# Delta-rule heads of the even mixing phase: one chunk of 128 tokens per tile, or two of 64

## The chip, the cores and the metric

The kernel runs on one core of a Trainium2 chip. The metric is the device time of one execution in microseconds (us). The engines are TensorE (PE in the rows, its weight loads PEld), VectorE (DVE), ScalarE (ACT), GpSimd (POOL) and SyncE (SP), which issues most transfers. Each takes its instructions in the order in which they were written, and they wait for one another by semaphores.

## The reference, cut to what matters

Two layers of a decoder trunk run on 2048 prompt tokens and 64 sample tokens. The even layer has retention heads and RWKV-7 heads side by side. The change touches the second kind, eight heads with a matrix state S of 64x64:

```python
def rwkv7_recurrence(r, log_decay, k, v, kk, a, S0):
    def step(S, inp):
        r_t, lw_t, k_t, v_t, kk_t, a_t = inp
        s_kk = jnp.einsum('bhvk,bhk->bhv', S, kk_t)
        S = (S * jnp.exp(lw_t)[:, :, None, :] - s_kk[..., None] * (kk_t * a_t)[:, :, None, :]
             + v_t[..., None] * k_t[:, :, None, :])
        return S, jnp.einsum('bhvk,bhk->bhv', S, r_t)
```

The projections that make r, k, v, the decays and a come before it; a group norm, a bonus term, gates and the output projection come behind it. The outputs are y and the final states.

## The kernel before

Four phases run one after the other: input projection of the even layer (names with `pe_`), even mixing (`me_`), input projection of the odd layer (`po_`), odd mixing (`mo_`). Only `mix_even_phase` is changed. A tile is 128 tokens; there are 16 prompt tiles and one tile with the 64 sample tokens (t = 16, `PT`).

Inside a tile the token loop is solved in chunk form. `factors` makes, per channel and token, key and receptance rows scaled by exponentials of the summed decays (`KR`) and their inverses (`BK`). `key_side`, `low_side` with `key_scores` and `receptance_scores` multiply them into score matrices of 128x128 per head: `IL` (the triangular system), `MG` (what acts on the values) and `G2T` (what acts on the solved rows). The inverse of the unit triangular system (`TF`) is built by doubling: `level_X` and `level_T` join blocks of 1, 2, 4, ... to blocks twice the size; a transposed copy and a masked copy on ScalarE and VectorE stand between them. The last level joins two blocks of 64, with `TB` as its helper. With the inverse at hand a tile takes this chain: `right_side` (state and values, bank A) -> copied by VectorE -> `solve` (bank B) -> `solved` scales it into `wv` -> `outputs_of_solved` and `state_of_solved` (banks C and D) -> `new_state`. The state passes once per tile.

The phase is software-pipelined. In one step of the loop (`for p, t, n, m, q in STEPS`) five neighbouring tiles are worked on: p = t-1 gets its output projection in eight pieces of six matmuls (`project`), t is solved, n = t+1 gets its inverse and scores, m = t+2 its decays, keys and factors, q = t+3 its low-rank inputs. The order on each engine is the order in which this loop writes the calls; the projection pieces stand between the parts whose results another engine has to copy. All eight PSUM banks are in use: A, B, C, D are shared in turn by scores, right side, outputs, transposes and sums, BX and BY belong to the levels and the low-rank input, BC to the projection.

At the end of a step `turn_mix` transposes the mixed rows of tile t into C and D; ScalarE rounds them into `mixT` and VectorE puts the remainder into `mixT_lo` (`split_mix`, L1215 in the rows). Only then may C and D be written again (`mixT_written0` for C, `mixT_written1` for D). On VectorE `split_mix` stands behind `lengths`, `inverse_roots`, `attention`, `mixed` and `low_products`.

A row's tile names are out<-in; `32*32`, `64*64`, `128*64` before the shape are the rows and columns of the array that the matmul uses. All f32 matmuls of this phase show two records each, so x16 is eight matmuls; the projection's show one. L1575 is `mm`, L1578 `turn`, L1215 the helper of all two-operand VectorE operations, L1055 that of all ScalarE ones, so a group is known by its tiles.

## Time and profile before

| | us |
|---|---|
| median of 3 runs (3108.75 to 3112.86) | 3109.13 |
| span of the profiled execution, its own time | 3114.7 |
| even mixing, steps t = 1 to 14 of it | 628.3 |
| TensorE busy over the span | 3014.0 |
| VectorE busy over the span | 1862.3 |
| ScalarE busy over the span | 1033.1 |
| GpSimd busy over the span | 504.7 |

No time is recorded for the profiled execution but its span, which is 5.6 us above the median. The even mixing phase lies between about 731 and 1575 us; its first turned mix starts at 840.75, and after it the full steps follow each other. Busy shares are means over the four phases and say little about one of them; the stretches in the rows below do.

### The profile page before, as it was taken

To read this page: it belongs to the slowest core of one execution; us is meant where nothing else is said; L and a number is where in the kernel's file an instruction comes from. 1 tells how busy PE (TensorE), PEld (TensorE's weight loads), DVE (VectorE), ACT (ScalarE), POOL (GpSimd) and SP (SyncE) were. 2 spreads that over 40 slices of the span, in tenths; PEclk is the share of its full clock that TensorE was granted. 3 is DMA by queue.
4 is the path that set the end of the run, shared out by engine and by line. 5 is a ranking of instruction groups with operands and counts; after the bars stand their busy time and mean duration, and the time that the engine had idled before them with its cause. 6 is when DMAs were issued, how large, how long until landed. Compare 5 with 4: busy or idle time off the path is not lost. (4 is left out here: it accounts for less than half of the span.)

```text
span 3114.7 us, 89589 instructions
## 1 busy us (share of the span) xinstructions
PE 3014.0 (97%) x38876; PEld 2738.6 (88%) x38876; DVE 1862.3 (60%) x3858; ACT 1033.1 (33%) x2337; POOL 504.7 (16%) x519
## 2 busy tenths in 40 slices
PE   9999999996999999999989999999996999999998
PEld 9999999996988888888779999999995788888876
DVE  5311223324777787777445156776665788888876
ACT  4211111113333444343157122222223344444441
POOL 0000000001333333333300000000001111111112
PEclk9999999998999999999899999999998999999999
DMA  4321212215233433333353221221214223333323
GB/s 167 97 74 60 74 61 77 70 47 180 73 102 114 126 120 109 115 125 105 112 184 115 68 70 63 77 77 62 77 47 156 84 84 97 97 97 97 97 96 130
DMA packets 222919, 302.22 MB, mean 97 GB/s; under 512 B 32184, under 2 KB 163520, under 8 KB 222528
## 3 DMA queue, kind: packets, MB, share of 16 engines
q1 hardware_dynamic: 213376, 266.54, 26.4%
q0 software_dynamic: 9152, 29.94, 3.0%
q8 instruction: 309, 5.06, 0.7%
q14 instruction: 82, 0.67, 0.1%
HBM read 200.70 MB, written 95.71 MB: 95 GB/s over the span
## 5 line engine op out<-in xcount | busy, mean ns | idle before, releaser
L363 DVE SCALAR_TENSOR_TENSOR po_stage<-po_work,po_cw,po_stage 128x424 f32<-128x424 f32 (+1 forms) x360 | 232.0, 644 | 27.6 <-issue 0.9
L482 PE MATMUL po_ps<-po_xnT_hi,po_w_hi 128*128 128x424 f32 x960 | 205.0, 355 | 0.0
L482 PE MATMUL po_ps<-po_xnT_hi,po_w_lo 128*128 128x424 f32 x960 | 204.4, 355 | 0.0
L482 PE MATMUL po_ps<-po_xnT_lo,po_w_hi 128*128 128x424 f32 x960 | 204.1, 354 | 0.0
L270 ACT ACTIVATE po_work<-po_ps 128x424 f32<-128x424 f32 (+1 forms) x120 | 61.7, 514 | 408.3 <-PE po_ps L482 408.3
L482 PEld LDWEIGHTS po_ps<-po_xnT_hi,po_w_hi 128*128 128x128 f32 x960 | 180.2, 188 | 5.2
L482 PEld LDWEIGHTS po_ps<-po_xnT_hi,po_w_lo 128*128 128x128 f32 x960 | 180.4, 188 | 4.5
L482 PEld LDWEIGHTS po_ps<-po_xnT_lo,po_w_hi 128*128 128x128 f32 x960 | 180.2, 188 | 4.6
L482 PE MATMUL pe_ps<-pe_w_hi,pe_xnT_hi 128*128 128x256 f32 x1088 | 154.1, 284 | 3.0 <-DVE pe_w_lo L382 2.3
L405 DVE TENSOR_SCALAR pe_stage<-pe_work,pe_cw 128x424 f32<-128x424 f32 (+1 forms) x65 | 28.2, 434 | 208.9 <-ACT pe_work L270 157.8
L482 PE MATMUL pe_ps<-pe_w_hi,pe_xnT_lo 128*128 128x256 f32 x1088 | 152.7, 283 | 0.0
L482 PE MATMUL pe_ps<-pe_w_lo,pe_xnT_hi 128*128 128x256 f32 x1088 | 152.7, 283 | 0.0
L482 PEld LDWEIGHTS pe_ps<-pe_w_hi,pe_xnT_hi 128*128 128x128 f32 x1088 | 140.0, 192 | 3.6 <-DVE pe_w_lo L382 2.8
L482 PEld LDWEIGHTS pe_ps<-pe_w_hi,pe_xnT_lo 128*128 128x128 f32 x1088 | 140.4, 192 | 0.0
L482 PEld LDWEIGHTS pe_ps<-pe_w_lo,pe_xnT_hi 128*128 128x128 f32 x1088 | 140.3, 192 | 0.0
L195 POOL DMA_DIRECT2D po_raw<-in_w_in_o x60 | 40.5, 679 | 609.4 <-DVE po_w_lo L382 608.6
L405 DVE TENSOR_SCALAR po_stage<-po_work,po_cw 128x424 f32<-128x424 f32 (+1 forms) x120 | 51.9, 432 | 144.0 <-ACT po_work L270 97.3
L195 POOL DMA_DIRECT2D pe_raw<-in_w_in_e x56 | 31.2, 558 | 578.4 <-DVE pe_w_lo L382 575.9
L270 ACT ACTIVATE pe_stage<-pe_ps 128x256 f32<-128x256 f32 x102 | 39.2, 385 | 255.4 <-PE pe_ps L482 255.3
L1575 PE MATMUL me_b<-me_w_hi,me_mixT 128*128 128x512 f32 x272 | 122.1, 449 | 1.3 <-DMA me_ring<-scratch_w_lo 0.9
L363 DVE SCALAR_TENSOR_TENSOR pe_stage<-pe_stage,pe_ps 128x256 f32<-128x256 f32 x68 | 28.6, 421 | 157.4 <-ACT pe_stage L270 157.4
L2861 PE MATMUL mo_b<-mo_w_hi,mo_mixT 128*128 128x512 f32 x272 | 118.7, 437 | 0.6
(463 smaller groups left out, 7237.1 us busy)
## 6 DMA issues: line engine op xcount, KB each, us to landing
me_ring<-scratch_w_lo SPq DMA_DIRECT2D x68, 512.0 KB, 3.8
mo_c<-scratch_ch_o SPq DMA_DIRECT2D x51, 512.0 KB, 3.5
scratch_ch_o<-po_stage SPq DMA_DIRECT2D x96, 212.0 KB, 1.9
scratch_tok_e<-pe_stage SPq DMA_DIRECT2D x136, 128.0 KB, 1.9
pe_raw<-in_w_in_e POOLq DMA_DIRECT2D x52, 256.0 KB, 3.8
me_xs<-scratch_ch_e SPq DMA_DIRECT2D x17, 768.0 KB, 6.3
po_raw<-in_w_in_o POOLq DMA_DIRECT2D x48, 256.0 KB, 3.8
scratch_ch_e<-pe_stage SPq DMA_DIRECT2D x52, 212.0 KB, 1.9
```

The costliest lines, as they stand in the source:

```text
L195: eng.dma_start(raw[r % RAW][:, :, 0:n], w_in[:, at:at + HK * n].rearrange("p (k n) -> p k n", k=HK)).then_inc(loaded(r)[0], 16)
L270: return nc.scalar.activation(o, i, f, **kw)
L363: return nc.vector.scalar_tensor_tensor(out=o, in0=a, scalar=s, in1=b, op0=op0, op1=op1)
L405: last = nc.vector.tensor_scalar(o, src, k, None, ALU.mult, ALU.bypass)
L482: last = nc.tensor.matmul(out, left.bitcast(F32R), right.bitcast(F32R), start=(i == 0 and k == 0), stop=(i == 2 and k == KD - 1))
L1575: return nc.tensor.matmul(o, l, r, start=start, stop=stop)
L2861: return nc.tensor.matmul(o, l, r, start=start, stop=stop)
```

## The change

A prompt tile is now two chunks of 64 tokens (`CK`), and the state is handed from the first to the second inside the tile. In each step:

- The decays are summed per chunk, and each chunk has its own middle and end factor (`emid`, `eend`, `fac` with a second index, three buffers of `fac`).
- All scores are made in 64x64 pieces on the diagonal (`with_own_chunk`): IL together with G2T by `key_scores`, both parts of MG by `key_side`. `receptance_scores` is gone. `IL`, `TF`, `MG` and `G2T` have 64 columns per head in place of 128. `TB` and the level of 64 are gone.
- `values_part` multiplies MG with the values for both chunks in 32 pieces, into A (right side) and C (outputs). The chunks of C are stored with their halves exchanged. `from_state` adds what comes from the state, once per chunk. `solve` and `state_of_chunk` run once per chunk. `outputs_of_solved` runs once, behind the second chunk.
- ScalarE copies the right sides and, new, the outputs (`outputs_of_values`), so that VectorE's `centre` reads SBUF.
- The calls are interleaved anew: chunk 0 is solved between pieces 0 and 1, chunk 1 between pieces 3 and 4; all eight pieces stand ahead of `level_T(n, 32)`.

```diff
+CK = 64
+            def values_part(t):
+                if t == PT:
+                    sample_state_products(t)
                 await_(pe, "o_copied", t)
-                await_(pe, "state_new", t - 1)
-                await_(pe, "mga_read", t)
-                await_(pe, "mgb_read", t)
-                for b in range(4):
-                    from_state(t, A_, b, 0)
-                    for h in (2 * b, 2 * b + 1):
-                        last_op = mm(A_[:, h * WN:(h + 1) * WN], MG[:, h, 0, :], tokV[t % 2][:, h, :], start=False, stop=h == H - 1)
-                last_op.then_inc(E["rhs_ready"], 1)
-
-            def outputs_of_values(t):
                 await_(pe, "mixT_written0", t - 1)
+                await_(pe, "mg_read", t)
+                await_(pe, "tok_written", t)
+                for h in range(H):
+                    cols = slice(h * WN, (h + 1) * WN)
+                    for w, bank in enumerate((A_, C_)):
+                        for c in range(2):
+                            at = rows_of(c)
+                            mm(bank[rows_of(c ^ w), cols], MG[at, h, w, :], tokV[t % 2][at, h, :], start=h == 0, stop=t == PT and c == 1 and h == H - 1)
+            def from_state(t, c):
+                at, over = rows_of(c), rows_of(1 - c)
+                await_chunk(pe, "state_new", t - 1 + c, 1 - c)
+                for b in range(4):
+                    cols = slice(b * P, (b + 1) * P)
...
+                    last_op = mm(A_[at, cols], l[0], r, start=False, stop=b == 3)
+                    mm(C_[over, cols], l[1], r, start=False, stop=False)
+                last_op.then_inc(E["rhs_ready"], 1)
...
+            def with_own_chunk(n, which, banks, event):
                 for b in range(4):
                     for k, bank in enumerate(banks):
                         p0 = 64 * k
-                        last_op = mm(bank[:, b * P:(b + 1) * P], BK[p0:p0 + 64, 0, b, :], KR[n % 2][p0:p0 + 64, b, which, :])
+                        for c in range(2):
+                            at = rows_of(c)
+                            last_op = mm(bank[at, b * P:(b + 1) * P], BK[p0:p0 + 64, which, b, at], KR[n % 2][p0:p0 + 64, :, b, at])
```

In the loop over the steps, on TensorE:

```diff
                 if t is not None:
-                    right_side(t)
+                    values_part(t)
+                    from_state(t, 0)
...
                 if n is not None:
                     level_X(n, 2)
-                if t is not None:
-                    outputs_of_values(t)
+                beside(4, 0)
...
+                    solve(t, 0)
                 if n is not None:
                     level_T(n, 2)
-                if t is not None:
-                    solve(t)
-                    if t < PT:
-                        state_of_values(t)
+                beside(4, 1)
...
+                    state_of_chunk(t, 0)
```

And on VectorE:

```diff
                     turn_blocks(n, 8)
                     mask(n, 16)
-                if n is not None:
-                    masked_scores(n)
+                if t is not None and t < PT:
+                    new_state(t, 1)
...
                     mask(n, 32)
+                if t is not None and t < PT:
+                    centre(t)
+                if n is not None:
                     diagonals(n)
```

What this does to the order is shown at three places, all in full steps around t = 5. A name in brackets is the semaphore waited for; some that begin with `pe_` are reused ones under their first name.

TensorE at the turn of a step, before: the last head pair of the right side in bank A, level X of 2, then the first matmul into bank C.

```order
L1575 MATMUL me_b<-me_s_wk,me_KR 128x128
L1575 MATMUL me_b<-me_tokV,me_MG 128x64 x2
L1575 MATMUL me_b<-me_TA,me_ILc 32x32 [waits me_T_written,me_first_T,me_tanh_ready]
L1575 MATMUL me_b<-me_TA,me_ILc 32x32 x31
L1575 MATMUL me_b<-me_s_wk,me_KR 128x128 [waits me_mixT_written0]
L1575 MATMUL me_b<-me_tokV,me_MG 128x64 x2
```

The same place after, from the turned mix on.

```order
L1594 MATMUL me_b<-me_ident,me_mix 128x128 [waits me_low_read,me_ret_mixed,me_mixed]
L1594 MATMUL me_b<-me_ident,me_mix 128x128 x7
L1591 MATMUL me_b<-me_tokV,me_MG 64x64 [waits me_mg_read,me_tok_written,me_mixT_written0,me_o_copied]
L1591 MATMUL me_b<-me_tokV,me_MG 64x64 x31
L1591 MATMUL me_b<-me_s_wk,me_KR 64x128 [waits me_state_new]
L1591 MATMUL me_b<-me_s_wk,me_KR 64x128 x7
L1591 MATMUL me_b<-me_TA,me_ILc 32x32 [waits me_T_written,me_first_T,me_tanh_ready]
```

The wait for `me_mixT_written0` moved from behind the right side and a level to the first matmul behind the turned mix; a projection piece follows the level.

VectorE around `factors`, before, from the mask of level 16.

```order
L1215 TENSOR_TENSOR me_XA<-me_b,me_blocks 128x256 [waits me_X_ready]
L1215 TENSOR_TENSOR me_G2T<-me_b,me_tab_p 128x4x128 [waits me_g20_ready]
L1215 TENSOR_TENSOR me_G2T<-me_b,me_tab_p 128x4x128 [waits me_g21_ready]
L1215 TENSOR_TENSOR me_KR<-me_kkr,me_ex 128x4x128 [waits me_g21_ready,me_g20_ready]
L1221 SCALAR_TENSOR_TENSOR me_BK<-me_th,me_ex 128x512
L1215 TENSOR_TENSOR me_BK<-me_kf,me_ex 128x512
L1215 TENSOR_TENSOR me_KR<-me_xs,me_ex 128x4x128
L1329 STREAM_TRANSPOSE me_TA<-me_TA 128x8x32 [waits me_T_written]
L1321 COPY me_XA<-me_b 128x256 [waits me_X_ready]
```

The same place after, from the mask of level 16 to the centring.

```order
L1255 TENSOR_TENSOR me_XA<-me_b,me_blocks 128x256 [waits me_X_ready]
L1255 TENSOR_TENSOR me_s_wk<-me_s_wk,me_b 64x4x64 [waits me_delta0_ready]
L1255 TENSOR_TENSOR me_s_wk<-me_s_wk,me_b 64x4x64 [waits me_delta1_ready]
L1255 TENSOR_TENSOR me_s_wk<-me_s_wk,me_fac 128x512 [waits me_fac_ready]
L1255 TENSOR_TENSOR me_KR<-me_kkr,me_ex 128x512 [waits me_mg1_ready,me_mg0_ready]
L1261 SCALAR_TENSOR_TENSOR me_BK<-me_th,me_ex 128x512
L1255 TENSOR_TENSOR me_BK<-me_kf,me_ex 128x512
L1255 TENSOR_TENSOR me_KR<-me_xs,me_ex 128x512
L1362 STREAM_TRANSPOSE me_TA<-me_TA 128x8x32 [waits me_T_written]
L1356 COPY me_XA<-me_b 128x256 [waits me_X_ready]
L1413 TENSOR_REDUCE me_st<-me_yw 128x8 [waits me_y_copied]
L1258 TENSOR_SCALAR me_st<-me_st 128x8
```

The two masked receptance scores are gone; the second new state stands ahead of the factors, and the centring behind the mask of level 32.

TensorE from the last projection piece to the key scores, before.

```order
L1575 MATMUL me_b<-me_ring,me_mixT 128x512
L1575 MATMUL me_b<-me_w_hi,me_mixT_lo 128x512
L1578 MATMUL me_b<-me_ident,me_z 128x128 [waits me_sums_copied]
L1578 MATMUL me_b<-me_ident,me_z 128x128
L1575 MATMUL me_b<-me_qkT 128x128 [waits me_tok_written,me_g2_read,me_qkT_written]
L1575 MATMUL me_b<-me_qkT 128x128 x3
L1575 MATMUL me_b<-me_TB,me_IL 64x64 [waits me_low_written,me_T_written,me_diagonals_copied]
L1575 MATMUL me_b<-me_TB,me_IL 64x64 x7
L1575 MATMUL me_b<-me_KR,me_BK 128x128 [waits me_lengths_ready,me_qkT_written]
L1575 MATMUL me_b<-me_KR,me_BK 128x128 x7
L1575 MATMUL me_b<-me_TF,me_TB 64x64 [waits me_X_masked]
L1575 MATMUL me_b<-me_TF,me_TB 64x64 x7
```

The same stretch after, from the second half of level 32.

```order
L1591 MATMUL me_b<-me_TA,me_XA 32x32 [waits me_X_masked]
L1591 MATMUL me_b<-me_TA,me_XA 32x32 x15
L1591 MATMUL me_b<-me_sq,me_pair 32x128 [waits me_tok_written,me_bonus_in,me_squares_ready]
L1591 MATMUL me_b<-me_sq,me_pair 32x128 x3
L1591 MATMUL me_b<-me_z,me_pair 32x128 x4
L1594 MATMUL me_b<-me_ident,me_z 128x128 [waits me_sums_copied]
L1594 MATMUL me_b<-me_ident,me_z 128x128
L1591 MATMUL me_b<-me_qkT 128x128 [waits me_tok_written,me_mg_read,me_qkT_written]
L1591 MATMUL me_b<-me_qkT 128x128 x3
L1591 MATMUL me_b<-me_KR,me_BK 64x128 [waits me_lengths_ready,me_qkT_written]
L1591 MATMUL me_b<-me_KR,me_BK 64x128 x15
```

The projection piece between sums and turned sums is gone from here (it stands ahead of level 32's second half), and so is the level of 64; the key scores are sixteen smaller matmuls.

## Rows read from the trace of the kernel before

**Rows 1.** The page, busy time of each engine over the span.
```profile
PE 3014.0 (97%) x38876; PEld 2738.6 (88%) x38876; DVE 1862.3 (60%) x3858; ACT 1033.1 (33%) x2337; POOL 504.7 (16%) x519
```

**Rows 2.** Stretches: from:to, length, busy us of PE, PEld, DVE, ACT, POOL; clock, DMA, GB/s.
```profile
841.70:1470.00 628.30, 622.09 (x12838) 523.76 (x12837) 483.94 (x980) 248.23 (x566) 237.91 (x253) 1.00 0.37 114
1021.80:1065.90 44.10, 44.10 (x919) 37.17 (x918) 34.67 (x71) 17.70 (x42) 16.90 (x18) 1.00 0.38 117
1402.40:1405.80 3.40, 1.92 (x29) 1.74 (x29) 0.93 (x2) 0.00 (x0) 0.00 (x0) 0.90 0.53 154
```

**Rows 3.** Timeline of PE, steps t=0 and 1: start, us, line, tiles, form, records.
```profile
840.16 0.66 PE L1575 MATMUL me_b<-me_tv,me_ks 128*64 128x128 f32 x8
840.75 1.09 PE L1578 MATMUL me_b<-me_ident,me_mix 128*128 128x128 f32 x8
841.67 0.39 PE L1575 MATMUL me_b<-me_s_wk,me_KR 128*128 128x128 f32 x2
...
848.89 2.00 PE L1575 MATMUL me_b<-me_rhs,me_TF 128*128 128x64 f32 x16
850.82 0.69 PE L1575 MATMUL me_b<-me_tokV,me_tokK 128*64 128x64 f32 x16
851.43 0.75 PE L1575 MATMUL me_b<-me_TA,me_ILc 32*32 32x32 f32 x64
852.12 0.50 PE L1575 MATMUL me_b<-me_w_hi,me_mixT 128*128 128x512 f32 x1
...
853.62 1.89 PE L1575 MATMUL me_b<-me_yw,me_G2T 128*128 128x64 f32 x16
...
858.34 1.13 PE L1575 MATMUL me_b<-me_KR,me_BK 64*128 64x256 f32 x8
...
869.96 0.69 PE L1575 MATMUL me_b<-me_TA,me_IL 32*32 32x32 f32 x32
...
878.74 1.14 PE L1575 MATMUL me_b<-me_TB,me_IL 64*64 64x64 f32 x16
879.82 1.16 PE L1575 MATMUL me_b<-me_KR,me_BK 64*128 64x128 f32 x16
...
882.24 0.70 PE L1575 MATMUL me_b<-me_s_ret,me_qsT 128*128 128x256 f32 x2
```

**Rows 4.** Timeline of DVE, step t=1, same columns.
```profile
856.22 0.85 DVE L1215 TENSOR_TENSOR me_s_wk<-me_s_wk,me_b 64x256 f32<-64x256 f32 x2 [2.18 <-PE me_b L1575]
857.15 0.69 DVE L1215 TENSOR_TENSOR me_s_wk<-me_s_wk,me_fac 128x512 f32<-128x512 f32 x1
...
858.27 0.69 DVE L1392 TENSOR_REDUCE me_st<-me_b 128x8 f32<-128x512 f32 x1
...
859.90 1.28 DVE L1215 TENSOR_TENSOR me_MG<-me_b,me_tab_p 128x512 f32<-128x512 f32 x2
...
868.27 0.69 DVE L1215 TENSOR_TENSOR me_KR<-me_kkr,me_ex 128x512 f32<-128x512 f32 x1
...
870.69 0.44 DVE L1329 STREAM_TRANSPOSE me_TA<-me_TA 128x256 f32<-128x256 f32 x1
871.20 0.42 DVE L1321 COPY me_XA<-me_b 128x256 f32<-128x256 f32 x1
...
874.94 0.42 DVE L1347 COPY me_TB<-me_b 32x256 f32<-32x256 f32 x1
```

**Rows 5.** Timeline of DVE, end of step t=5.
```profile
1057.71 0.17 DVE L1218 TENSOR_SCALAR me_n<-me_b 128x8 f32<-128x8 f32 x1 [1.12 <-PE me_b L1578]
...
1059.48 0.69 DVE L1323 COPY me_TB<-me_b 64x512 f32<-64x512 f32 x1
...
1063.29 1.29 DVE L1215 TENSOR_TENSOR me_IL<-me_b,me_n 128x512 f32<-128x512 f32 x2
...
1068.14 1.25 DVE L1215 TENSOR_TENSOR me_mixT_lo<-me_b,me_mixT 128x512 fp32r<-128x512 f32 x2
```

**Rows 6.** Timeline of PE, step t=13, the longest gap.
```profile
1403.88 0.28 PE L1575 MATMUL me_b<-me_TA,me_ILc 32*32 32x32 f32 x10 [1.74 <-issue]
```

More of the change, by code:

```diff
@@ L523, in even_tables @@
 def even_tables(seg):
-    i, strict, incl = seg_tables(seg)
+    i, _, incl = seg_tables(seg)
+    near = min(seg, CK)
+    strict_c, incl_c = (m.reshape(2, CK, 2, CK)[0, :, 0].repeat(2, 0).reshape(CK, 2, CK).transpose(1, 0, 2).reshape(P, CK)
+                        for m in seg_tables(near)[1:])
     lg = np.log1p(-np.exp2(-np.linspace(5.0, 12.0, RH)))
@@ L636, in mix_even_phase @@
         BK = sb("BK", [P, 2, 4, P])
-        KR = [sb(f"KR{j}", [P, 4, 2, P]) for j in range(2)]
+        KR = [sb(f"KR{j}", [P, 2, 4, P]) for j in range(2)]
         tokB = [sb(f"tokB{j}", [P, 4, P]) for j in range(2)]
@@ L1478, in _ @@
                     raw_keys(m)
+                if t == 0:
+                    dve.wait_ge(s_wl[7], 16)
+                if t is not None:
+                    solved(t, 0)
+                if m is not None:
                     decays(m)
@@ L1498, in _ @@
                     turn_blocks(n, 4)
-                if t is not None:
+                if t is not None and t < PT:
+                    solved(t, 1)
+                if t == PT:
                     centre(t)
-                if t == PT:
                     for h in range(4):
@@ new lines, in solve, with state_of_chunk @@
+            def solve(t, c):
+                at = rows_of(c)
+                if c == 0:
+                    pe.wait_ge(s_ptc, LV[t + 1])
+                    await_(pe, "diagonals_copied", t)
+                    await_(pe, "ret_state_new", min(t, PT - 1))
+                await_chunk(pe, "rhs_copied", t, c)
+                for h in range(H):
+                    last_op = mm(B_[at, h * WN:(h + 1) * WN], TF[at, h, :], rhs[at, h, :])
+                last_op.then_inc(E["u_ready"], 1)
+            def state_of_chunk(t, c):
+                at = rows_of(c)
+                if c == 0:
+                    await_(pe, "mixT_written1", t - 1)
+                for left, right in ((tokK, tokV[t % 2]), (tokB, wv)):
+                    if left is tokB:
+                        await_chunk(pe, "wv_ready", t, c)
+                    for b in range(4):
+                        for half in range(2):
+                            p0 = 64 * half
+                            last_op = mm(D_[p0:p0 + 64, b * WN:(b + 1) * WN], left[t % 2][at, b, p0:p0 + 64], right[at, 2 * b + half, :],
+                                         start=left is tokK and b == 0, stop=left is tokB and b == 3)
+                            if left is tokB and b == 3:
+                                last_op.then_inc(E[f"delta{half}_ready"], 1)
@@ L1650, in outputs_of_solved @@
                 last_op.then_inc(E["y_ready"], 1)
-            def state_of_solved(t):
-                for b in range(4):
-                    for half in range(2):
-                        p0 = 64 * half
-                        last_op = mm(D_[p0:p0 + 64, b * WN:(b + 1) * WN], tokB[t % 2][:, b, p0:p0 + 64], wv[:, 2 * b + half, :], start=False, stop=b == 3)
-                        if b == 3:
-                            last_op.then_inc(E[f"delta{half}_ready"], 1)
             def quarter(k):
@@ L1905, in _, with beside @@
                 last_step = p == PT
+                def beside(count, *parts):
+                    if p is not None and not last_step:
+                        for part in parts:
+                            project(p, part)
+                    elif p is None and n is not None:
+                        keep_clock(count)
                 if t is not None:
-                    right_side(t)
+                    values_part(t)
+                    from_state(t, 0)
                 if n == 0:
@@ L1957, in _ @@
                 if n is not None:
+                    level_X(n, 8)
+                beside(4, 4)
+                if t is not None and t < PT:
+                    outputs_of_solved(t)
+                    state_of_chunk(t, 1)
+                if n is not None:
+                    key_side(n)
+                    level_T(n, 8)
+                beside(4, 5)
+                if t == PT:
+                    sample_wk_state(0)
+                if n is not None:
                     level_X(n, 16)
-                    receptance_scores(n)
                     turn_q_k(n)
```

406 lines of the change are left out of this document (163 added, 243 removed).

## The prediction

> **What bounds the kernel now.** I read the page first: TensorE is busy 97% of the span [rows 1], but that is a mean over four phases, so the next view is busy time by stretches. The change touches only the even mixing phase. Its fourteen full steps (t = 1 to 14) fill 628.3 us, 44.9 each, and TensorE is busy 622.1 of them at full clock; one step in the middle shows 44.10 of 44.10 [rows 2]. So a step lasts as long as TensorE's own work. VectorE is busy 34.7 of the 44.1 us, ScalarE 17.7, GpSimd 16.9: free on paper. The third view is the timeline of a step on TensorE [rows 3] and VectorE [rows 4, 5], because free on paper says nothing of order. It shows a close race at the turn of a step. VectorE works without a pause from the key lengths (1057.71) to the rounding remainder of the turned mix (mixT_lo, 1068.14) [rows 5], and TensorE needs the first half of that remainder before it may overwrite bank C. Before the change this is hidden: behind the turn of mix TensorE first fills bank A (half of the work from 841.67 to 848.89) and runs a doubling level, and only then touches C [rows 3].
>
> **Prices on TensorE.** Matmuls overlap, so the price of a group is the distance to the next start. By [rows 3]: 8 matmuls of 64 columns through the full array 1.93 (848.89 to 850.82). The same with 64 columns of weights, column halves in turn: 8 in 0.61, 0.076 each. A 128*64 tile with 128 moving columns: 4 in 0.59, 0.147 each (840.16 to 840.75). One 64*64 tile used again and again: 8 in 1.08, 0.135 each (878.74 to 879.82). Row halves in turn, 64*128 with 128 moving columns: 8 in about 1.16. A level 0.69, a projection piece 1.50 (852.12 to 853.62).
>
> Removed per step: right side and outputs of values 7.22 less two levels, 5.84; solve 1.93; state of values 0.61; outputs of solved 1.89; state of solved 0.61 by the same form; key side twice 1.13; receptance scores 1.16; both parts of level 64 and the key scores 3.50 (878.74 to 882.24). Sum 17.8.
>
> Added: from the state 16 at 0.147, 2.36; solve 16 on one tile after the other, 2.16; state 32 at 0.076, 2.44; outputs of solved 16 with row halves in turn, half of 0.135, 1.08. Two prices have no row. The 32 pieces of the values part, with rows and columns in turn: serial 4.3, four at once 1.1; I take two at once, 2.2, because the rows of this size show halves sharing and nothing more. The 16 score pieces with 128 moving columns: one alone costs between 0.135 and 0.27 (half of the 64*128 form's overlap), say 0.2; four at once 0.8, serial at most 4.3; I take two at once, 1.6, and the same for the key scores. Sum 13.4. TensorE is relieved of 4.4 us a step, down to 40.5.
>
> **Banks.** Pieces of both row halves now write one bank at a time. Before does that already with smaller tiles: 16 matmuls of 32*32 over two row groups (32 records) take 0.69, and 32 over four row groups of one bank (64 records) take 0.75 [rows 3], so four row groups share a bank at twice the rate of two. The Trainium skill (TensorEngine Tiling (Array Packing), Restrictions and Gotchas, Gotcha 1) says that different row tiles cannot access one PSUM bank at the same time; by that rule values part, outputs and scores would be serial. The trace of the 32-row tiles disagrees; no run shows 64-row ones.
>
> **The waits that take the work's place.** I walk one step of the changed order from the start of the values part to that of the next. The values part stands directly behind the turn of mix and writes A and C in alternation, so its first matmul waits for mixT_written0.
> - TensorE to the end of level X of 16: six pieces 9.0, seven level groups 4.8, from the state 2.36, solve 2.16, state 2.44, outputs 1.08, values 2.2, scores 1.6: 25.7. I find no wait on the way: each copy of a right side (0.6 on ScalarE) and each solved chunk (0.69 on VectorE) has a projection piece or a level over it, and the first new state is ready just before it is read. If a cover fails, that copy's 0.6 to 0.7 is added.
> - VectorE: mask 0.42, second new state 1.6 (856.22 to 857.84), which now stands ahead of the factors where the masked receptance scores stood, factors 2.5 (868.27 to 870.77) [rows 4]; with 0.25 of handing over 4.8. TensorE has 2.7 of work here (turn of q and k, a level, a piece) and waits about 2. Queued behind it are level 32 and the sums, which VectorE waits for.
> - TensorE: 12 turns at 0.115 (eight from 840.75 to 841.67) and level X of 32, 2.0, handing over 0.1 [rows 3].
> - VectorE: mask to statistics 3.7 (871.20 to 874.94 with one small operation) less two copies into TB, 0.5, plus the centring, moved here, 1.6 (858.27 to 859.90), plus half a residual 0.69: 5.6 [rows 4]. TensorE comes earlier, since the last projection piece was moved ahead of the sums and level 64 is gone: it waits for the lengths.
> - VectorE: lengths to mixT_lo 10.4, less the copy of level 64, 0.7, plus four operations of 256 columns (0.42 each, as at 871.20 [rows 4]) for two of together 1.29, 0.3, plus the first half of mixT_lo 0.6, handing over 0.15: 10.8 [rows 5]. TensorE may turn mix only when the key products are read, 6.5 into this (1057.71 to 1064.58 with the same corrections), is done by 7.5, and waits 3.2 at the values part.
>
> Sum 25.7 + 4.8 + 2.1 + 5.6 + 10.8 = 49.0 against 44.9: +4.1 a step. The step is no longer TensorE's work but a loop through both engines, with 8.5 us of waits on TensorE. What ScalarE gains (two right sides, two output copies, 0.6 each) and GpSimd (one multiply of 0.2) lies beside it; no DMA is moved past another.
>
> **Clock.** Waits of this length have cost clock before: with a gap of 1.74 us before 1403.88 [rows 6] the granted clock fell, to a mean of 0.90 over 1402.4 to 1405.8 [rows 2]. A stretch of 3.4 us at half clock costs up to 1.7 us. I take a third of one per step, 0.6, since part of it falls where TensorE would wait anyway.
>
> **Sum.** Fifteen steps (t = 0 to 14; in t = 0 idle matmuls stand in for the pieces, around the same loop) by 4.7: +70 us. The start of the phase, steps 15 and 16 and the other three phases I take at nothing: no full loop runs there. The profiled execution's span is 3114.7, 5.6 above the median of 3109.1, so I carry the difference over: 3179 us. Ends of the unknown costs: all pieces four at once (1.9 less per step) 15 times 2.8, 3151; with column halves sharing fully as well (from the state, state and outputs halved, another 2.9) the loop is 44.2 and the kernel 3099 to 3108. Two clock stretches in each step (3.4 in place of 0.6) 3221.
>
> **Rivals.**
> 1. TensorE stays the bound and the relief shows: 15 times -4.4, 3043 us, or a part of it. For it: 44.10 busy of 44.10. It decides at one point: TensorE's waits per step must stay below the 4.4 saved. I count 8.5, so VectorE's chain from the factors to mixT_lo would have to be 4 us shorter than its rows. Chance 15%.
> 2. The array shares more than the rows show and cancels the waits: 3099 to 3115. Against: no 64*64 row below 0.135, no column halves below 0.076. Chance 6%.
> 3. One row half at a time on a bank: values 4.3, outputs 2.16, scores 4.3 lengthen the front by 5.9, 15 times 10.6: 3268. Against: the 32-row rows. Chance 6%. This is the case that the Trainium skill's rule on banks (TensorEngine Tiling (Array Packing), Gotcha 1) would give.
> 4. The forecast's loop with a clock drop at most waits: 3195 to 3225. Chance 13%.
> 5. The forecast, 3116 to 3195: 60%.
>
> About 0.2% (6 us) can be told from no change. Faster 0.17 (rival 1 and a part of 2), same 0.05, slower 0.78. The range 3100 to 3225 leaves out most of rival 1 and rival 3.
>
> **What would show it.** Full steps of 48 to 51 us with TensorE busy about 41; a wait of about 3 us before the first 64*64 piece of the values part, released by mixT_lo; one of about 2 us before the turn of the factors, released by KR; smaller ones before the turned sums and the key scores; VectorE without a pause from the mask of 32 to mixT_lo; values part near 2.2, scores near 1.6, each solve near 1.1. I am wrong if the step is under 45 us, if TensorE is still busy over 97% of it, or if the longest wait lies inside a chunk's own chain (right side, solve, new state).

## The result, and the profile after

| | before | after |
|---|---|---|
| median of 4 runs, us | 3110.99 | 3196.11 (3189.01 to 3212.76) |
| ratio, 95% interval | 1 | 1.028 (1.0254 to 1.0306) |
| span of the profiled execution, us | 3114.7 | 3191.9 |

Slower by 85 us. Forecast were 3179 in 3100 to 3225, and slower with a chance of 0.78. The page of after, which answers to [rows 1]:

```profile
PE 2959.6 (93%) x40204; PEld 2666.2 (84%) x40204; DVE 1829.2 (57%) x3806; ACT 1060.9 (33%) x2388; POOL 522.4 (16%) x534
```

Each engine does about as much as before (within 4%), and the kernel takes longer: time went into waits. The stretches of after, with the columns of [rows 2]: the fourteen full steps, then one step at full clock and one that began at half clock.

```profile
848.90:1548.60 699.70, 579.50 (x13958) 465.26 (x13956) 460.05 (x939) 272.09 (x609) 253.58 (x266) 0.92 0.33 103
1048.30:1097.20 48.90, 39.31 (x1000) 31.25 (x998) 32.47 (x67) 20.26 (x48) 18.31 (x20) 1.00 0.34 105
1097.20:1147.40 50.20, 43.35 (x1000) 34.92 (x998) 33.48 (x69) 18.88 (x42) 18.17 (x19) 0.86 0.34 106
```

699.70 us stand against 628.30: 50.0 a step for 44.9. In [rows 2] TensorE was busy 44.10 of 44.10; now it is busy 39.31 of 48.90. What it waits for in these fourteen steps (engine, line, tile and releaser; us in total, times, longest):

```profile
PE me_b L1591 <- issue: 49.3, 33, 3.3
PE me_b L1594 <- DVE me_KR L1255: 20.0, 14, 2.4
PE me_b L1594 <- DVE me_G2T L1255: 17.5, 11, 2.0
PE me_b L1591 <- DVE me_n L1319: 16.3, 14, 1.2
PE me_b L1594 <- ACT me_z L1078: 15.1, 14, 1.4
```

"issue" says that the profile found no releaser. The timeline of TensorE through one step tells more (start, duration, line, tiles, form, records, and the idle time ahead):

```profile
1050.84 1.16 PE L1591 MATMUL me_b<-me_tokV,me_MG 64*64 64x64 f32 x64 [2.35 <-issue]
1051.93 1.09 PE L1591 MATMUL me_b<-me_s_wk,me_KR 128*64 128x128 f32 x16
...
1054.59 0.24 PE L1591 MATMUL me_b<-me_TA,me_ILc 32*32 32x32 f32 x2 [0.90 <-issue]
...
1056.36 1.14 PE L1591 MATMUL me_b<-me_rhs,me_TF 64*64 64x64 f32 x16
...
1076.46 0.66 PE L1594 MATMUL me_b<-me_ident,me_qk 128*128 128x128 f32 x4
...
1081.16 0.44 PE L1594 MATMUL me_b<-me_ident,me_BK 128*128 128x128 f32 x2 [0.56 <-DVE me_KR L1255]
...
1082.62 0.69 PE L1591 MATMUL me_b<-me_TA,me_IL 32*32 32x32 f32 x32
1083.24 0.50 PE L1591 MATMUL me_b<-me_w_hi,me_mixT 128*128 128x512 f32 x1
...
1087.16 0.44 PE L1594 MATMUL me_b<-me_ident,me_z 128*128 128x128 f32 x2 [1.05 <-ACT me_z L1078]
...
1089.41 1.10 PE L1591 MATMUL me_b<-me_KR,me_BK 64*64 64x128 f32 x32 [1.17 <-DVE me_n L1319]
...
1096.26 1.06 PE L1594 MATMUL me_b<-me_ident,me_mix 128*128 128x128 f32 x8 [1.99 <-DVE me_G2T L1255]
1100.11 1.98 PE L1591 MATMUL me_b<-me_tokV,me_MG 64*64 64x64 f32 x64 [2.79 <-issue]
```

Most of the "issue" time, 38.6 of 49.3 us, is the wait ahead of the values part (1100.11). VectorE's end of the step, which answers to [rows 5], gives its releaser: the remainder begins at 1099.36, its first half is done some 0.6 later, and the values part starts at 1100.11.

```profile
1088.76 0.15 DVE L1258 TENSOR_SCALAR me_n<-me_b 128x8 f32<-128x8 f32 x1
...
1090.42 1.23 DVE L1255 TENSOR_TENSOR me_yw<-me_yw,me_st 128x512 f32<-128x512 f32 x1
1091.72 1.37 DVE L1255 TENSOR_TENSOR me_yw<-me_yw,me_g 128x512 f32<-128x512 f32 x1
1093.17 1.62 DVE L1255 TENSOR_TENSOR me_mix<-me_yw,me_Bt 128x512 f32<-128x512 f32 x1
...
1099.36 1.25 DVE L1255 TENSOR_TENSOR me_mixT_lo<-me_b,me_mixT 128x512 fp32r<-128x512 f32 x2
```

The other "issue" stops are another matter. The one at 1054.59 is inside a group of 64 alike matmuls, behind the 62nd. Outside the wait for the values part there are 20 of them in the fourteen steps, 11.1 us, where before had 6 with 4.8.

The length of a step varies mainly in one place. From the first values product to the turn of q and k the fourteen steps take 24.9 to 27.1 us; from there to the turn of the factors 4.70 to 4.72 in twelve of them (4.21 and 5.52 in the others); from there to the next values part 18.95 to 19.64 in all.

### The profile page after: what moved, and what is told of

Same layout as the page of the kernel before. It is cut to its first block and busy times, and to the rows that moved or that the text cites. A ratio compares the mean times of both kernels' runs of the same rounds, so it can differ in the third digit from the quotient of the medians.

```text
span 3191.9 us, 92223 instructions
## 1 busy us (share of the span) xinstructions
PE 2959.6 (93%) x40204; PEld 2666.2 (84%) x40204; DVE 1829.2 (57%) x3806; ACT 1060.9 (33%) x2388; POOL 522.4 (16%) x534
```

## The experiments

The theory going in: the step is a loop through TensorE and VectorE, and an edit inside the loop moves the step by its own length. Its rival: TensorE's own work sets the step, and order doesn't matter. A ratio is always against the kernel before on the same chip; that kernel had medians of 3111 to 3121 from chip to chip, so the ratios compare across jobs better than the microseconds.

**x1_remainder, one wait of the loop shortened.** On VectorE, in after, the first half of the remainder stands right behind the four 32-row products of `low_products` and no longer behind all of it:

```diff
                     tt(ILc[at], IL[at, :, k % 2 * Q:k % 2 * Q + Q], bc1(mask[at], H), M)
+                if t is not None:
+                    split_mix(t, (0,))
                 dve.drain()
```

> The changed kernel, with one VectorE operation moved: the first half of the remainder of the turned mix (mixT_lo, bank C) is taken right behind the four 32-row products of low_products instead of behind the whole of it, 1.4 us earlier. Loop theory (a step is the chain TensorE front - factors - VectorE tail - mixT_lo): each of 15 steps is 1.4 us shorter, 21 us, to about 3175; the wait at the values part falls from 2.8 to about 1.4 us. Rival (the step is long because of TensorE's own smaller pieces and their clock, the wait is only filled from elsewhere): no change, within 6 us of 3196.

Measured 3171.16 (3168.71 to 3174.68), ratio 1.0188 (1.0162 to 1.0215): 25 us less than after. The wait at the values part falls to 1.46 in eight of the fourteen steps and is 1.6 to 2.7 in the rest, and the stretch from the turn of the factors to the next values part takes 17.6 to 17.8 in nine of them, where after has 18.95 to 19.64. The loop theory holds, and this half of the remainder is what the values part waits for.

**x2_state, another place of the loop.** The second new state ahead of the mask of 16:

```diff
                     turn_blocks(n, 8)
-                    mask(n, 16)
                 if t is not None and t < PT:
                     new_state(t, 1)
+                if n is not None:
+                    mask(n, 16)
```

> The changed kernel, with the second new state on VectorE put ahead of the mask of level 16 instead of behind it (VectorE waits for that level there for 1.4 us). Loop theory: the factors are ready 1.3 us earlier, 15 steps, 19 us, to about 3177, and the wait before the turn of the factors goes. Rival (VectorE is not on the loop between level 16 and the factors): within 6 us of 3196.

Measured 3175.03 (3171.64 to 3191.22), ratio 1.021 (1.0174 to 1.0246): 21 us less. The wait named by the prediction is gone from TensorE (850 to 1500 us):

```profile
PE me_b L1595 <- DVE me_KR L1255: 1.0, 6, 0.2
```

In after, the same stretch has 17.6 us of it. The stretch that the edit aims at, from the turn of q and k to the turn of the factors, takes 3.5 us in the median step for 4.7. The profiled execution, though, is the slowest of the four (3191.22; the others have 3171.64 to 3176.39), and its steps are 49.77 us for 49.98: the front of the step rose from 26.1 to 27.2 in the mean, with stops (outside the values part) of 21.8 us in fourteen steps for 11.1. So the profile shows the gain of the edited stretch, and only the times show that of the kernel.

**x3_piece7, a piece put into the loop.** The last projection piece back between the sums and their turn, where it stood before the change:

```diff
-                beside(4, 7)
...
                     sums(m)
+                beside(4, 7)
                     turn_sums(m)
```

> The changed kernel, with the last projection piece put back to where it stood before the change, between the sums and the turned sums. Loop theory: the piece was and is in a stretch where TensorE waits for VectorE, so nothing moves, within 6 us of 3196, and the wait before the turned sums (1.06 us) is filled. Rival (TensorE's gaps there are what was lost by moving the piece): 15 times the 1.06 us of that wait, 16 us faster, about 3180.

Measured 3206.5 (3198.81 to 3215.77), ratio 1.0302 (1.0269 to 1.0336). It is 10 us over after, where within 6 was expected; the intervals of the two ratios overlap, so a change is not shown, and the rival's 3180 is refuted. The wait for ScalarE's z falls from 14.1 to 4.8 us (850 to 1500), and the piece's own length takes its place: 1.6 us in a wait of 1.05, which the expectation did not count.

**x4_c_first, the suspected wait alone, in the kernel before.** Old scheme with full heads; only the outputs of the values (bank C) come directly behind the turned mix, and the right side (bank A) takes their place:

```diff
-                    right_side(t)
+                    outputs_of_values(t)
...
                     level_X(n, 2)
-                    outputs_of_values(t)
+                    right_side(t)
```

> The kernel before, with only the order of two groups on TensorE changed: the outputs of values (bank C) come first behind the turned mix and the right side (bank A) behind level X of 2. No chunks, no smaller pieces. If losing the cover over mixT_lo costs what the loop theory says, TensorE waits about 2.9 us at bank C in 15 steps: 44 us, with some clock loss 45 to 65, so 3155 to 3175 against 3111. Rival (the cost of the change lies in the chunk chain and the pieces): under 15 us, below 3126.

Measured 3288.54 (3278 to 3292), ratio 1.0556 (1.0519 to 1.0594): the expectation missed by over 110 us. The wait at bank C has the expected size; one for XA stands beside it that was not expected (850 to 1600 us):

```profile
PE me_b L1575 <- DVE me_mixT_lo L1215: 35.7, 13, 2.8
PE me_b L1575 <- DVE me_XA L1215: 18.6, 14, 1.3
```

That is 2.75 + 1.33 = 4.1 a step, 15 times 4.1 = 61 of 178 us. The rest, 7.8 a step, fits the clock: between 850 and 1500 us TensorE stands at half clock for 17 to 20 us in each step, 229 us in all, where the kernel before has 3.4 us in all of its fourteen steps. One step in stretches, columns as in [rows 2]:

```profile
1071.50:1075.00 3.50, 0.76 (x8) 0.56 (x6) 3.26 (x7) 3.42 (x10) 1.19 (x2) 1.00 0.11 43
1075.00:1078.50 3.50, 3.50 (x22) 3.50 (x20) 1.61 (x6) 0.94 (x3) 2.57 (x3) 0.57 0.40 154
1078.50:1096.00 17.50, 16.17 (x259) 14.98 (x258) 6.40 (x10) 2.46 (x7) 1.14 (x2) 0.50 0.38 112
1096.00:1100.00 4.00, 4.00 (x101) 3.69 (x100) 1.11 (x3) 0.58 (x2) 1.76 (x2) 1.00 0.00 0
```

TensorE waits (0.76 busy of 3.50), falls to half clock (1.2 GHz), and stays there for 17 to 20 us although it is busy nearly all of that time; the wait for XA lies inside it (1.33 us, ahead of 1086.96). It came back to 2.4 GHz in this step with the first projection piece.

**x8_piece_behind, does the work behind the wait bring the clock back?** x4 with the projection piece directly behind the outputs of the values:

```diff
                     outputs_of_values(t)
+                if p is not None and not last_step:
+                    project(p, 0)
```

> The kernel before with the outputs of the values first behind the turned mix (3289 in the form run earlier, granted clock at half for 17 to 20 us in each step), and now one projection piece directly behind those outputs. Theory (how long the clock stays down is set by what TensorE does behind the wait; it came back with the first projection piece): the clock is back some 10 earlier per step, time 3180 to 3220. Rival (the clock's low stretch follows from the wait alone): 3280 within 10.

Measured 3289.02 (3286.13 to 3301.88), ratio 1.0568 (1.0538 to 1.0598): the time is the rival's. The stretches of one step show why:

```profile
1082.00:1085.50 3.50, 0.77 (x8) 0.57 (x6) 3.25 (x8) 3.42 (x10) 1.19 (x2) 0.96 0.15 59
1085.50:1092.00 6.50, 6.50 (x27) 6.25 (x28) 1.93 (x6) 1.26 (x4) 2.89 (x3) 0.50 0.36 134
1092.00:1096.00 4.00, 4.00 (x90) 3.51 (x89) 0.00 (x0) 0.00 (x0) 0.00 (x0) 1.00 1.11 327
1096.00:1098.50 2.50, 1.17 (x70) 1.01 (x68) 2.02 (x4) 0.00 (x0) 0.00 (x0) 1.00 0.34 118
1098.50:1112.50 14.00, 14.00 (x200) 12.37 (x202) 7.83 (x14) 3.52 (x10) 5.01 (x5) 0.51 0.02 4
```

The clock is back about 7 us after it fell, during the piece; then the next wait (1.33 idle in 1096.0 to 1098.5) takes it down for another 14. That the work behind a wait decides how long half clock lasts is consistent with both traces, but not shown, since the second drop hides any gain.

**x5_pieces, three places of the loop at once, the same work.** In after, the pieces one or two places later:

```diff
                     level_X(n, 8)
-                beside(4, 4)
...
                     level_T(n, 8)
-                beside(4, 5)
...
                     level_T(n, 16)
-                beside(4, 6)
+                beside(4, 4)
...
                     level_X(n, 32)
-                beside(4, 7)
+                beside(4, 5)
...
                     sums(m)
+                beside(4, 6)
+                if m is not None:
                     turn_sums(m)
...
                     ret_delta(n)
+                beside(4, 7)
```

> After with the projection pieces placed one turn later each: 0 to 3 ahead of the solution, 4 behind level 16, 5 behind the solution's last product, 6 between the sums and their turn, 7 ahead of the turned mix. TensorE's work is the same. Theory (the step is a loop through VectorE and TensorE, and what stands in it between the scores' sums and the solution lengthens it by its own time): one piece of 1.5 leaves the front and two places of the loop fill waits of 2 to 2.5, so about 3.0 a step less, 15 steps x 3.0 = 45, time about 3151 (3135 to 3170). Rival (TensorE's own work sets the step, order is no matter): 3196 within 6.

Measured 3200.69 (3187.08 to 3205.73), ratio 1.028 (1.0246 to 1.0314): no change, where the theory said -45. But the waits did go (850 to 1500 us):

```profile
PE me_b L1591 <- issue: 72.0, 48, 3.2
PE me_b L1591 <- DVE me_n L1319: 11.5, 13, 1.2
PE me_b L1591 <- ACT me_TA L1078: 7.4, 13, 0.6
PE me_b L1594 <- DVE me_G2T L1255: 5.2, 13, 0.4
PE me_b L1594 <- DVE me_KR L1255: 3.0, 4, 1.7
```

Releasers other than issue come to 27.1 where after has 62.7 (17.6 + 15.9 + 15.1 + 14.1); issue went from 46.4 to 72.0. Without the wait for the values part, the stops of the fourteen steps are 36 with 34.2 us, 2.4 a step, for 20 with 11.1. Two neighbours:

```profile
1076.16 0.32 PE L1591 MATMUL me_b<-me_XA,me_TA 32*32 32x32 f32 x15 [0.54 <-issue]
1077.07 0.74 PE L1591 MATMUL me_b<-me_TA,me_ILc 32*32 32x32 f32 x64 [0.59 <-ACT me_TA L1078]
1077.74 0.66 PE L1594 MATMUL me_b<-me_ident,me_qk 128*128 128x128 f32 x4
1078.43 0.58 PE L1591 MATMUL me_b<-me_XA,me_TA 32*32 32x32 f32 x44
1080.58 0.38 PE L1591 MATMUL me_b<-me_XA,me_TA 32*32 32x32 f32 x20 [1.57 <-issue]
```

Both stand inside a group of 64, behind the 49th and the 44th, so no operand explains them. Between them lie 15 + 64 + 4 + 44 = 127 matmul records. Stops elsewhere are 127 apart as well, or twice or three times that. So a new theory: TensorE's instructions come in blocks, and where small matmuls stand dense it runs out of them.

**x6_diag, the three slow operations.** VectorE's three mix operations took 1.51 + 0.69 + 0.69 = 2.9 in before and 1.23 + 1.37 + 1.62 = 4.2 in after, where GpSimd multiplies at the same time. The edit lets GpSimd begin earlier:

```diff
-                if t is not None and t < PT:
-                    centre(t)
                 if n is not None:
                     diagonals(n)
+                if t is not None and t < PT:
+                    centre(t)
+                if p is not None and p < PT and t is not None and t < PT:
+                    residual(p, 0)
                 if t is not None:
                     norm_stats(t)
```

> After with two places of VectorE exchanged: the diagonals are copied ahead of the centring, and the residual of the pair stands between the centring and the statistics, so that GpSimd's rotation starts some 1.6 earlier and is done with its own products before VectorE forms the three mix operations. Theory (those three cost 4.2 where they cost 2.9 before because GpSimd's two products run beside them, and they stand in the loop): 1.3 x 15 = 20 less, about 3176, the three back near 2.9. Rival (they are long for another reason, or the copies ahead push the residual back by as much): 3196 within 6.

Measured 3200.16 (3186.82 to 3216.02), ratio 1.0287 (1.0244 to 1.0331): nothing gained. VectorE, same operations, one step:

```profile
1136.89 1.14 DVE L1255 TENSOR_TENSOR me_yw<-me_yw,me_st 128x512 f32<-128x512 f32 x1
...
1142.47 0.90 DVE L1255 TENSOR_TENSOR me_yw<-me_yw,me_st 128x512 f32<-128x512 f32 x1
1143.45 1.62 DVE L1255 TENSOR_TENSOR me_yw<-me_yw,me_g 128x512 f32<-128x512 f32 x1
1145.14 0.69 DVE L1255 TENSOR_TENSOR me_mix<-me_yw,me_Bt 128x512 f32<-128x512 f32 x1
```

The three are down to 3.2, but an operation ahead of them, now beside GpSimd's rotation, went from 0.69 to 1.14, and TensorE's wait for z rises from 14.1 to 36.5. In its place the wait for the products ahead of the turned mix (G2T) falls from 15.9 to 1.6. The slowing was moved to another place of the same loop.

**x7_all: x1, x2, x5 and x6 together.**

> After with four edits together: the first half of the remainder's low part right behind its products, the state formed ahead of the mask of 16, the pieces placed as in the kernel before this one but one, and the diagonals ahead. Theory (each takes its own time from the one loop: 1.6, 1.4, 3.0 and 1.3 a step, as far as TensorE's own work of about 40 a step allows): 15 x 6 to 7.3 = 90 to 110 less, 3086 to 3106, at or below the kernel before. Rival (the edits overlap, TensorE's work with its own gaps sets the step once two or three are in): 3115 to 3140.

Measured 3168.97 (3163.99 to 3180.98), ratio 1.0191 (1.0158 to 1.0224). The gains don't add; even the rival's 3115 to 3140 is missed. Stops 36 with 33.9 us in the fourteen steps; thirteen more of 0.44 us each, always ahead of the same retention product, are left out (x12 shows why).

**x9_two and x10_three: which of them add.** x9 has the edits of x1 and x2; x10 those and the pieces of x5.

> After with two of the earlier edits together: half of the remainder right behind its products, and the state formed ahead of the mask of 16. Loop theory (each cuts its own wait, they are at different places of the step): the two gains add, 25 + 21 = 46 less than 3196, so 3150 (3143 to 3158). Rival (TensorE, once less held up, stands for its instructions: in the traces so far it idles inside groups of alike matmuls, about 127 matmuls after the last such stop, whatever the group): part of the gain comes back as such stops, 3158 to 3172.

> The same two edits and the later places of the projection pieces, without the exchange on VectorE. Loop theory: 3150 or less. Instruction theory (the later pieces make the front of the step denser in small matmuls, so TensorE stops there for instructions as it did with the pieces moved alone, where 2.7 a step of such stops stood against 3.0 gained): 3150 to 3170, no better than the two edits by more than 10, with 2 to 3 us a step of idle time put down to issue outside the wait for the values part.

| | ratio (interval) | us per step | stops outside the values part, us in 14 steps |
|---|---|---|---|
| after | 1.028 (1.0254 to 1.0306) | 49.98 | 11.1 |
| x1_remainder | 1.0188 (1.0162 to 1.0215) | 48.92 | 16.4 |
| x2_state | 1.021 (1.0174 to 1.0246) | 49.77 | 21.8 |
| x9_two | 1.0136 (1.0109 to 1.0164) | 47.83 | 16.4 |
| x10_three | 1.0169 (1.014 to 1.0199) | 48.08 | 38.4 |
| x7_all | 1.0191 (1.0158 to 1.0224) | 48.24 | 33.9 |

x9 measured 3162.68 beside a before of 3121.02. From after's ratio, 1.028 - 0.0092 - 0.007 = 1.0118 would be full addition (the two ratios of x1 and x2); it lies in x9's interval, and 1.0136 of 3111 is 3153, in the loop theory's range. The time as measured, 3162.68, is in the rival's 3158 to 3172, and the interval reaches into both: x9 doesn't separate them. The gains add in the main, and a part came back as stops (16.4 us for 11.1). x10 measured 3173.38; it is not better than x9, and 22.0 us more of stops stand where the pieces' gain was expected. Loop theory (3150 or less) fails here; 3173 is 3 us over the instruction theory's range, which otherwise holds with 2.7 us of stops a step.

**x11_filler: instructions that need nothing.** x7 with small matmuls in the wait ahead of the values part:

```diff
+                if 0 < t < PT:
+                    for j in range(96):
+                        at = slice(32 * (j % 4), 32 * (j % 4) + 32)
+                        mm(A_[at, 0:32], ident_sb[at, at], ident_sb[at, at])
                 await_(pe, "mixT_written0", t - 1)
```

> The kernel with all four edits (3169), and in each step from 1 to 15 another 96 matmuls of 32x32 on four places of the array, in the wait of about 1.5 that stands ahead of the values part; their results are overwritten. They take about 1.1 of that wait at the price of the solution's (64 in 0.75), so by TensorE's time they cost nothing. Rival (loop or TensorE work bound): 3169 within 6. Instruction theory (the front of the step runs as fast as instructions come, 127 matmuls in 3.4 to 4.6): 96 more of them delay it by 1.5 to 3 a step, 15 x that = 22 to 45 more, 3191 to 3214, with the stops inside groups of alike matmuls longer or more.

Each of the 96 calls left two matmul records, as the other f32 products here do, so it was 192 matmuls a step and not 96; by the price of a level (64 records in 0.75) 2.25 us, 0.8 more than the wait covers. That accounts for 12 us. Measured 3256.92 (3246.49 to 3265.73) beside a before of 3121.02, ratio 1.0427 (1.039 to 1.0464): 0.0236 over x7, 73 us or 4.9 a step. That is 43 us above the expected 3191 to 3214, in whose sum the fillers were counted as half as many; with twice the 22 to 45 it would have been 3213 to 3259. The trace shows the mechanism bare:

```profile
1330.35 1.45 PE L1597 MATMUL me_b<-me_ident 32*32 32x32 f32 x149
1334.84 0.57 PE L1597 MATMUL me_b<-me_ident 32*32 32x32 f32 x43 [3.04 <-issue]
```

These 192 matmuls read a constant and wait for no engine between one and the next. TensorE runs 149 of them in 1.45 us and then stands for 3.04 us inside the row; in other steps such a stop is as long as 4.75. Nothing but the supply of instructions is left to wait for. 192 are 1.51 blocks of 127; 4.9 a step makes 3.2 us a block, close to the shortest distance between neighbouring stops in any of these traces, 3.3 us. That is an estimate: the 4.9 hold the fillers' own time and some clock as well.

**x12_shift: the same filler, once only (48 calls, 96 matmuls, in step 1).**

> The kernel with all four edits, with 48 such matmuls once only, in step 1. Instruction theory (blocks of a fixed number of instructions): from step 2 on every stop inside a group stands 48 matmuls earlier in the program than in the kernel with four edits (a stop behind the 49th of the 64 XA of level 16 would be behind the 1st), and the distance between neighbouring stops is still about 127. Rival (the stops come from the operands of those groups): the stops stay at the same matmuls. Time the same, 3169 within 15.

One run, 3186.18, where a before of 3121.02 and x7's ratio give 3181. I count the matmul records from the first of a step's values part to each stop, and take the rest by 127. By the factor of two above, the shift to look for is 96 and not 48.

| step | x7: stops at (rest) | x12: stops at (rest) | x7's rest less 96 |
|---|---|---|---|
| 2 | 483, 610 (102, 102) | 135, 261, 643, 769 (8, 7, 8, 7) | 6 |
| 5 | 142, 649, 776 (15, 14, 14) | 555, 681 (47, 46) | 45 to 46 |
| 9 | 319, 574, 701 (65, 66, 66) | 479, 606 (98, 98) | 96 to 97 |
| 10 | 332, 587, 714 (78, 79, 79) | 111, 492, 619 (111, 111, 111) | 109 to 110 |
| 12 | 485 (104) | 137, 645, 771 (10, 10, 9) | 8 |
| 13 | 498, 752 (117, 117) | 150, 403, 531, 658, 784 (23, 22, 23, 23, 22) | 21 |

In all thirteen steps from 2 to 14 every rest of x12 is one of x7's less 96, to within 2. One stop keeps its place in both: 0.44 us behind the 948th record, ahead of a retention product. It is a wait of another kind, and serves as the check that what moved was not the whole step. Stops of x12, step 13, with the groups they fall into:

```profile
1454.02 0.32 PE L1597 MATMUL me_b<-me_XA,me_TA 32*32 32x32 f32 x15 [1.01 <-issue]
1459.91 0.33 PE L1597 MATMUL me_b<-me_yw,me_G2T 64*64 64x64 f32 x4 [1.08 <-issue]
1463.20 0.26 PE L1597 MATMUL me_b<-me_XA,me_TA 32*32 32x32 f32 x6 [0.46 <-issue]
```

The stops moved by what was put in front, 96 matmuls in one place up to thirteen steps earlier, and kept their distance. They belong to the place in the instruction stream and not to an operand. The Trainium skill (Runtime: NRT & Kernel Launch, Instruction fetch mechanics) says that each engine's sequencer fetches instructions in blocks of 256, the next while it executes the current one, and that this is mostly hidden. The trace agrees with the block: every matmul has a weight load of its own (40204 records of each), so 127 of them are 254 instructions, and 256 leaves two for waits and the like. It disagrees that it is hidden, with 38.4 us of stops in x10's fourteen steps.

The fetch itself is in the traces too. The pages of before, after and x11 list a queue of kind "instruction" (packets, MB, share of 16 DMA engines):

```profile
q8 instruction: 309, 5.06, 0.7%
q8 instruction: 319, 5.23, 0.7%
q8 instruction: 341, 5.59, 0.7%
```

Its packets are all of 16384 bytes, one for every 126 matmul records (38876, 40204 and 43084 of them), and in the even mixing phase no two start less than 3.29 us apart. The trace has the time of each packet. The stops inside a group of alike matmuls, from t = 1 to t = 15 of all fourteen traces, are 300; every one of them ends 1.1 to 1.6 us after such a packet has landed, while of moments taken at random in x5's steps 7% lie so. The stop of 3.04 us above ends at 1334.84, its packet runs from 1332.48 to 1333.46. In x5 the two neighbours end at 1076.16 and 1080.58, the packets land at 1074.92 and 1079.21. That TensorE stands until a packet of instructions has arrived is shown by this. Why a packet is not asked for earlier stays open.

## Why the prediction was right, point by point

**The bound and the loop.** Right. The step at full clock (1050.84 to 1100.11) against the walk:

| stretch of the loop | forecast | measured |
|---|---|---|
| values part to the end of level X of 16 | 25.7 | 25.62 (1050.84 to 1076.46) |
| to the turn of the factors | 4.8 | 4.70 (to 1081.16) |
| turn and level X of 32 | 2.1 | 2.08 (to 1083.24) |
| mask of 32 to lengths | 5.6 | 5.52 (to 1088.76) |
| lengths to the values part | 10.8 | 11.35 (to 1100.11) |
| sum | 49.0 | 49.27 |

The first line is right by luck, by errors that cancel. Its work was mis-sized: the values part costs 1.09 where 2.2 was forecast and the scores 1.02 to 1.2 where 1.6 was (64*64 pieces do run four at once, the lower bound for the first; [rows 3] has only one tile alone, 0.135 each, and here 32 pieces take 1.09, 0.034 each). From the state is 1.02 for 1.18, a solve 1.07 for 1.08. In their place stand stops for instructions, 0.90 + 0.23 + 0.26 = 1.4 in this step, which the prediction did not have at all, and pieces of 1.59 for 1.50. By the prediction's own sum the measured sharing (1.1 less for the values part, about 0.5 for the scores) would have given some 3155. In the mean of the fourteen steps this line took 26.1; stops outside the values part come to 0.8 a step there, and half clock adds to it (below).

**The waits.** Forecast 3.2 ahead of the values part, about 2 ahead of the factors; measured about 2.8 and 20.0/14 = 1.4. The two "smaller ones" are 1.1 to 1.2 each. TensorE turns mix 7.5 into the last stretch (1096.26 - 1088.76) and not 6.5, since the three mix operations ahead of the key products are longer; it waits 2.0 there, a wait that the list of signs does not name (17.5 us in fourteen steps). x1 and x2 confirm the first two as parts of the loop: 25 and 21 us for edits of 1.4 and 1.3 a step.

**The last stretch.** 11.35 for 10.8. The three mix operations cost 1.3 more than before, because GpSimd's two products now stand beside them; the prediction took their durations from rows where they had VectorE nearly alone. Other operations of the stretch give back about 0.7 (among them the four 32-row products 1.71 for 2.03, the four of 256 columns 1.50 where 1.59 to 1.68 was taken), and from the start of the remainder to the values part it is 0.75 as forecast: together the +0.55.

**Banks.** Rival 3, which the Trainium skill's rule on row tiles and banks (TensorEngine Tiling (Array Packing), Restrictions and Gotchas, Gotcha 1) would give, is refuted for 64-row tiles too: the values part's two row halves write banks A and C in turn and 32 pieces take 1.09, the price of four at once.

**Clock.** Forecast 0.6 a step. The mean granted clock over the fourteen steps is 0.92, 1.00 in one of the stretches shown and 0.86 in the next. There are 18 stretches at half clock, of 3.4 to 6.8 us, 105.8 us in all: 7.6 a step, a little more than the "two clock stretches in each step" for which the prediction gave 3221. They cost much less than the 3.4 that it took for them, since part of them falls where TensorE waits anyway. An estimate: the three steps whose first line ran at full clock (5, 7 and 9) last 49.04 in the mean, all fourteen 49.98, so about 0.9 a step. The term was too small by a third.

**The sum.** t = 1 to 14: +71.4, 5.1 a step for 4.7. t = 0: +8.3 for +4.7. What was taken at nothing: step 15 +9.9 (TensorE stands 2.46 and 4.43 there; the first is a stop for instructions, 1.5 us behind its packet, the second stands ahead of the sampled queries and was not pursued), and from there to the end of the phase -6.1. Together +83.5; the spans differ by 77.2, so the rest of the kernel gave back 6.3, 5.4 of it behind this phase. Forecast: +70. The mechanism was right; what was off are the clock, the ends of the phase, and the stops for instructions, a term that the sum did not have and that wrong prices of the small products covered.

**The rivals.** Rival 1 (TensorE stays bound) fails on its own point: waits of more than 8 a step against 4.4 saved (the measured saving is 44.10 - 39.31 = 4.8). It is true all the same that sharing is fuller than the rows showed (rival 2's first half), and the time saved there was not gained: stops for instructions and the clock took its place.

**Left open.** The whole gain of x9 brings after from 1.028 to 1.0136; no version of the chunked scheme reached the kernel before. The supply of instructions now has a share in that, 997 matmuls a step (13958/14) where before has 917 (12838/14, [rows 2]), but how fast the loop would be without it was not run. Nor was a run made that keeps the clock up: x8 tried it and brought a second drop.

## What to carry to other kernels

When work is cut into smaller pieces to relieve the busiest engine, walk the step once around through every engine: here 4.8 us were saved and 9.6 us of waits and stops appeared, because work that covered a copy was gone. Count instructions as well as busy time: where small matmuls stand dense, moving them closer together can give back in stops what it takes from waits, and such stops look like "issue" in the middle of a group of alike instructions. Where the trace has the packets of the instruction queue, look whether one lands just ahead of each stop's end. A gain that several edits share (one wait, one supply) does not add; run the pairs. And check each term of a sum that came out right: two wrong ones had cancelled here.

## What the runs showed of the hardware

- Instructions: stops at every 127th matmul (each with its weight load) or a multiple, 0.15 to 4.75 us long, each ending 1.1 to 1.6 us after a 16384-byte packet of the instruction queue has landed, in stretches of 32*32 and 64*64 matmuls; neighbouring stops 3.3 us apart at the least, so about 26 ns per matmul with its weight load over a long stretch, while 149 in a row ran in 1.45 us.
- Array: 32 f32 products on four 64*64 tiles take 1.09 us, 0.034 each, although both row halves write the same bank; alone on one tile they take 0.135 each.
- Clock: in x4 a wait of 2.75 us is followed by 17 to 20 us at half clock, TensorE 92% busy in the 17.5 shown and with a second wait of 1.33 us inside; in after a wait as long is followed by 3.4 to 6.8 us.
- VectorE beside GpSimd: a product of 128x512 f32 from SBUF takes 0.69 alone and 1.1 to 1.6 beside a GpSimd product. The Trainium skill (GPSIMD Engine Reference, Specifications) says that the two share their SBUF interfaces; the trace agrees, with this price.
